# Pooled output maps multiplied between the second tile's projection blocks, half of their copies on VectorE, and transposes placed one block later

### Which function is being tuned?

```python
hn = rmsnorm(h, norm_mix_g[0])
z = hn @ even_w_in[0]                            # 1536 columns: u, v, zb
u, v, zb = gelu(z[..., :512]), gelu(z[..., 512:1024]), z[..., 1024:]
ya = mixer_a(u, v, ...)                          # u * (W_s norm(v) + b)
pooled = trailing_means(zb) - zb                 # windows 2, 4, 8, 16
yb = einsum("bsgc,gcd->bsgd", pooled, b_w_pool[0]) * b_scale[0]
h = h + concatenate([ya, yb]) @ even_w_out[0]
h = h + swiglu(rmsnorm(h, norm_ffn_g[0]), gate, up, down)
# layer 1: combined projection, mixers C and D, projection, residual, swiglu
```

### What was edited?

The products of the first `out0` unit are put behind block 0 of tile 1's `z`, those of the second behind block 1. The first unit's copies stay on ScalarE, the second's go to VectorE, with a semaphore each. The last `pooling` moves behind the halo block of the output projection. The first two tiles' transposes after the output projection, and the first tile's after the feed-forward part, each move one block further back, the last of them between the steps of the feed-forward projection that follows.

```diff
 # TensorE
+        two = [use(), use()]
         for t in range(2):
             for b in blocks_of(t):
                 z(t, b, pos, view)
+                if t == 1 and b < 2:
+                    fold(b, two[b][0], two[b][1][0])
         release(S.ps, ("z", 1, NB - 1))
-        two = [use(), use()]
-        pooling()
-        for half, (pos, (view,)) in enumerate(two):
-            fold(half, pos, view)
         for k, b in enumerate(out_even(0, two)):
-            if k > 1:
-                tr(0, 1, blocks_of(0)[k - 2])
+            if k == 0:
+                pooling()
+            if k > 2:
+                tr(0, 1, blocks_of(0)[k - 3])
         for b in out_even(1, two):
-            if b < 2:
-                tr(0, 1, b + 2)
-            if b > 1:
-                tr(1, 1, b - 2)
+            if b < 3:
+                tr(0, 1, b + 1)
+            else:
+                tr(1, 1, 0)
         release(S.ps, ("o0", 1, NB - 1, 1), 2)
-        tr(1, 1, 2)
         for fc in ffn_up(0, 0):
-            if fc == 1:
-                tr(1, 1, 3)
+            if fc < 3:
+                tr(1, 1, fc + 1)
...
         for k, b in enumerate(ffn_down_by_block(0, 0, 1)):
-            if k > 1:
-                tr(0, 2, blocks_of(0)[k - 2])
-        tr(0, 2, 2)
+            if k > 2:
+                tr(0, 2, blocks_of(0)[k - 3])
         for fc in ffn_up(0, 1, range(1)):
-            if fc == 0:
-                tr(0, 2, 3)
+            if fc < 3:
+                tr(0, 2, fc + 1)
 # ScalarE: zs(t), and the copies tr_copy moved as the transposes are
                 left = t, b
+                if t == 1 and b == 0:
+                    fold(unit_views(3)[0])
...
         pooling(*left)
-        for half in range(2):
-            fold(half, unit_views(3 + half)[0])
 # VectorE, behind the spatial products of both tiles
+        for g in range(4):
+            group = ("fold", 1, g)
+            w.wait_ge(S.ps, group)
+            e.tensor_copy(out=unit_views(4)[0][:, 4 + g, :], in_=bank(group)[:]).then_inc(*S.folded[1].up(g))
+            empties(group, S.folded[1], g)
```

More of the change, by code:

```diff
@@ L310, in build @@
     S.pooled = signal("pooled")
-    S.folded = signal("map_folded")
+    S.folded = [signal(f"map_folded{i}") for i in range(2)]
     S.wpool = signal("wpool_scaled")
@@ L557, in out_even @@
                 w.wait_ge(S.pooled, (t, b))
-                w.wait_ge(S.folded, (1, 3))
+                w.wait_ge(S.folded[0], 3)
+                w.wait_ge(S.folded[1], 3)
                 out_block("o0", t, b, mix_of(t), ecols(t, b), two)
@@ L862, in pooling, with fold @@
             empties(("pl", t, b), S.pooled, (t, b))
-        def fold(half, view):
+        def fold(view):
             for g in range(4):
-                group = ("fold", half, g)
+                group = ("fold", 0, g)
                 w.wait_ge(S.ps, group)
-                e.activation(out=view[:, 4 + g, :], in_=bank(group)[:], func=AF.Copy).then_inc(*S.folded.up((half, g)))
-                empties(group, S.folded, (half, g))
+                e.activation(out=view[:, 4 + g, :], in_=bank(group)[:], func=AF.Copy).then_inc(*S.folded[0].up(g))
+                empties(group, S.folded[0], g)
         def zs(t, left=None):
@@ L980, in act_program @@
             square(0, 1, b0[k])
-            if k > 1:
-                tr_copy(0, 1, b0[k - 2])
+            if k > 2:
+                tr_copy(0, 1, b0[k - 3])
         for b in range(NB):
-            if b < 2:
-                tr_copy(0, 1, b0[b + 3])
             square(1, 1, b)
-            if b > 1:
-                tr_copy(1, 1, b - 2)
-        tr_copy(1, 1, 2)
+            if b < 3:
+                tr_copy(0, 1, b + 1)
+            else:
+                tr_copy(1, 1, 0)
         for fc in ffn_up(0, 0):
-            if fc == 1:
-                tr_copy(1, 1, 3)
+            if fc < 3:
+                tr_copy(1, 1, fc + 1)
         for k in range(len(b0)):
             square(0, 2, b0[k])
-            if k > 1:
-                tr_copy(0, 2, b0[k - 2])
-        tr_copy(0, 2, 2)
+            if k > 2:
+                tr_copy(0, 2, b0[k - 3])
         for fc in ffn_up(0, 1, range(1)):
-            if fc == 0:
-                tr_copy(0, 2, 3)
+            if fc < 3:
+                tr_copy(0, 2, fc + 1)
         in_odd(0, False)
@@ L1603, in use @@
                     if u[1] == "out0":
-                        w.wait_ge(S.folded, (int(u[3] > 0), 3))
+                        w.wait_ge(S.folded[int(u[3] > 0)], 3)
                     e.dma_start(out=kept_d[u].ap(), in_=ring[s][:, 0:unit_size(u)]).then_inc(*S.keep[s].up(pos))
```

### Where does the old version spend its time?

One profiled execution on the slowest core, in us unless ns is written; L12 is line 12 of the kernel. 1 busy time (PEld: TensorE's weight loads), 2 busy tenths in 40 slices (PEclk: granted clock), 3 DMA queues, 4 the chain that ended last, 5 costly groups with the idle time before them and its releaser, 6 DMA issues.

```text
span 2650.3 us, 38040 instructions; the slowest of 8 cores (2640.5 to 2650.3 us)
## 1 busy us (share of the span) xinstructions
PE 2572.5 (97%) x13030; PEld 1230.6 (46%) x13030; DVE 1586.1 (60%) x2378; ACT 685.6 (26%) x1183; POOL 338.5 (13%) x548
## 2 busy tenths in 40 slices
PE   6899998999999999999999999999999999999998
PEld 3484644444444444444444444444444444444443
DVE  5523886754568554784638837487366855479632
ACT  4422214222132221322223212222123222131221
POOL 3101003101011011100101111201111001010100
PEclk9999999999999999999999999999999999999999
DMA  9698996997479764853647545465546646463352
GB/s 220 143 209 178 219 238 169 189 226 217 157 204 216 217 213 156 249 172 135 238 152 218 185 163 195 154 237 166 189 180 197 206 153 214 158 195 138 137 183 103
DMA packets 151724, 496.17 MB, mean 187 GB/s; under 512 B 85200, under 2 KB 85584, under 8 KB 108400
## 3 DMA queue, kind: packets, MB, share of 16 engines
q1 hardware_dynamic: 136848, 406.90, 45.2%
q0 software_dynamic: 14688, 86.83, 17.9%
HBM read 482.98 MB, written 63.96 MB: 206 GB/s over the span
## 4 chain that ended last, share of the span: by engine, by line
PE 90%; DMA 6%; DVE 2%; issue 1%; ACT 1%; POOL 0%; SPq 0%; DVEq 0%; ACTq 0%; POOLq 0%
PE ps L452 54%; PE ps L615 20%; PE ps L460 12%; DMA kept<-sb_wr 4%; DMA sb_wr<-w_units 2%; PE ps L641 1%; PE ps L444 1%; DMA sb_h<-x 1%; DVE sb_h L1122 0%; DVE sb_hnt L1059 0%; DVE sb_h L1119 0%; PE ps L504 0%; PE ps L488 0%; ACT sb_hnt L802 0%; POOL sb_rsd L1401 0%
## 5 line engine op out<-in xcount | busy, mean ns | idle before, releaser
L452 PE MATMUL ps<-sb_hA,sb_wr 128*128 128x512 bf16 (+1 forms) x4160 | 834.5, 362 | 0.8 <-DVE sb_h L1122 0.8
L452 PE MATMUL ps<-sb_hB,sb_wr 128*128 128x512 bf16 (+1 forms) x3200 | 691.9, 378 | 11.7 <-DMA sb_wr<-w_units 7.9
L1172 DVE SCALAR_TENSOR_TENSOR sb_acc<-sb_hc,sb_cw,sb_acc 128x512 f32<-128x512 bf16 x960 | 670.5, 751 | 0.0
L452 PEld LDWEIGHTS ps<-sb_hA,sb_wr 128*128 128x128 bf16 x4160 | 406.4, 98 | 420.1 <-issue 3.2
L615 PE MATMUL ps<-sb_wr,sb_actT 128*128 128x512 bf16 x2612 | 573.3, 380 | 4.2 <-DVE sb_h L1122 3.4
L452 PEld LDWEIGHTS ps<-sb_hB,sb_wr 128*128 128x128 bf16 x3200 | 311.4, 98 | 384.4 <-issue 18.3
L1135 DVE TENSOR_TENSOR sb_actT<-ps,sb_Fall 128x512 bf16<-128x512 f32 (+2 forms) x376 | 246.4, 656 | 343.9 <-PE ps L452 327.6
L886 ACT ACTIVATE sb_Fall<-ps 128x512 f32<-128x512 f32 (+2 forms) x376 | 214.1, 571 | 888.8 <-PE ps L452 668.6
L1122 DVE TENSOR_TENSOR sb_h<-ps,sb_h 128x512 f32<-128x512 f32 x256 | 164.0, 685 | 425.7 <-PE ps L615 344.4
L615 PEld LDWEIGHTS ps<-sb_wr,sb_actT 128*128 128x128 bf16 x2612 | 254.5, 98 | 312.2 <-issue 11.8
L802 ACT ACTIVATE sb_hnt<-sb_h 128x1024 bf16<-128x1024 f32 x161 | 168.8, 1050 | 345.2 <-DVE sb_h L1122 339.8
(11 more groups left out here) (118 smaller groups left out, 1125.6 us busy)
## 6 DMA issues: line engine op xcount, KB each, us to landing
sb_wr<-kept SPq DMA_DIRECT2D x240, 1024.0 KB, 6.5
sb_wr<-w_units POOLq DMA_DIRECT2D x53, 1024.0 KB, 15.5
sb_wr<-kept SPq DMA_DIRECT2D x52, 896.0 KB, 4.7
kept<-sb_wr SPq DMA_DIRECT2D x36, 1024.0 KB, 14.6
sb_g<-grow SPq DMA_DIRECT2D x38, 512.0 KB, 9.6
sb_h<-x SPq DMA_DIRECT2D x33, 512.0 KB, 11.2
out<-sb_h POOLq DMA_DIRECT2D x28, 512.0 KB, 3.6
sb_wr<-w_units POOLq DMA_DIRECT2D x10, 896.0 KB, 12.8
```

Of the source, the lines that this page charges most:

```text
L452: i = e.matmul(p[:, 0:n], view[:, k, oc * 128:(oc + 1) * 128], src[:, k, seg[0]:seg[1]], start=k == 0, stop=k == KC - 1)
L1172: e.scalar_tensor_tensor(out=acc[:, c, :], in0=src, scalar=col, in1=acc[:, c, :], op0=ALU.mult, op1=ALU.add).then_inc(*S.tap.up((t, c, j)))
```

### What were the times without the change?

| What | us |
|---|---|
| time, median of 3 runs | 3097.11 |
| time, lowest and highest of these runs | 2656.76, 3138.09 |
| time of the profiled execution | 2651.84 |
| its span, slowest core | 2650.3 |
| its spans over the 8 cores | 2640.5 to 2650.3 |
| TensorE (PE) busy | 2572.5 (97%) |
| VectorE (DVE) busy | 1586.1 (60%) |
| ScalarE (ACT) busy | 685.6 (26%) |

### What was expected?

TensorE was taken to set the pace, its idle gaps on the path to the end. Gains of 3.0 + 8.2 + 1.7 = 12.9 us, of which 11 us expected at the end, gave 2644 us, range 2631 to 2657 us.

### What happened to the run time?

Change in run time: -0.63%.

| What | before | after |
|---|---|---|
| time, lowest to highest of the runs compared, us | 2654.97 to 2656.76 (2 runs) | 2636.87 to 2642.93 (4 runs) |
| time of the profiled execution, us | 2651.84 | 2638.73 |
| its span, slowest core, us | 2650.3 | 2637.2 |
| its spans over the 8 cores, us | 2640.5 to 2650.3 | 2627.9 to 2637.2 |
| TensorE busy, us | 2572.5 | 2567.2 |

The ratio of the times is 0.9937, with an interval of 0.9913 to 0.9961: faster by 0.63%, some 17 us, and by 10 to 23 us with the interval. The two profiled executions differ by 13.1 us. Two further runs of before, at 3097 and 3138 us, were in a slower state that some executions here fall into, and are left out of the comparison.

What follows compares the result with a forecast made beforehand.

Steps and rivals of the forecast that it cites:

- Products between the z blocks hide their copies and give 3.0 us: Output projection's halo block: pooled products placed between z blocks hide their copies behind later z blocks, removing 3.0 us of waiting.
- The copies need two engines: Pooled products' eight copies, 4.02 us on ScalarE alone, were to hide behind later z blocks, four on each of two engines.
- A block in front of each transpose removes 8.2 us of waiting: Transposes waiting for VectorE's norm: a block of work before each outlasts the longest wait, removing 4.8 and 3.4 us.
- The dip of TensorE's clock (0.70 granted for 5.7 us) follows from idle time and gives back 1.7 us: Behind the 3.2 us gap: if the clock dip followed from the idle time before it, about 1.7 us more return.
- forecast sum of 12.9 us: Total gain where the change acts: 3.0 for copies, 8.2 for transposes, 1.7 for the clock dip.
- Not all need reach the end; the 3.3 us of the second feed-forward half may be lost waiting for weights, so 11 us of the 12.9: Transfers at their limit from 175 us: 3.3 us gained at second feed-forward half may be lost; 11 us gain expected.
- From 11 us of gain to 2644 us: Whole kernel: 11 us gain against the profiled execution's time and the lowest timed run, giving 2644 us.
- New waits on weights and a lower clock behind them (2668 us): Strongest way to a slower kernel: TensorE, ahead of saturated transfers, waits on weights with lower clock behind, ending near 2668 us.

### Why was the prediction right in its mechanism and short in its size?

Main cause. The kernel is faster by 0.63% (0.39 to 0.87) because TensorE, on the path throughout this part, no longer stops for other engines. Before, on the slowest core, it waited 3.0 us for the copies of the pooled products, 4.8 us for two halo transposes (one behind the output projection, one behind the feed-forward part) and 3.4 us for two block transposes in the same two places; in the changed kernel, its one wait between 60 and 290 us is 0.7 us that was there before. By the median over the 8 cores this puts TensorE 12.5 us ahead at the first columns of layer 1, and 11.8 us are left at the end of the profiled execution.

- *Products between the z blocks hide their copies and give 3.0 us:* right. With this part alone the halo block started 3.8 us sooner and the kernel was 4.8 us faster (2.4 to 7.4). Of the further 0.8 us, 0.5 was a wait for the last `z` block's copy, which the halo block now covers, and 0.3 is only order, as the last pooled block's products now come behind the halo block. The Trainium skill, in Perfetto Trace Analysis, Optimization Strategy, says that interleaving stretches with different limits may help; this case agrees, as the 3.0 us wait for copies that had a stretch to themselves is gone.
- *The copies need two engines:* the prediction counted four on each, and for TensorE it did not matter. With all eight on ScalarE they ended 2.0 us before the halo block needed them, and TensorE reached layer 1's columns within 0.1 us of the changed kernel.
- *A block in front of each transpose removes 8.2 us of waiting:* right. With the transposes moved alone, all four waits were gone. With the two behind the feed-forward part put back (1.6 and 1.7 us of waiting), TensorE reached layer 1 3.4 us later.
- *The dip of TensorE's clock (0.70 granted for 5.7 us) follows from idle time and gives back 1.7 us:* right for the slowest core, the one profiled before the forecast, and only for it. On the other seven cores of the kernel before, the dip (0.66 to 0.71 granted from 88 to 93 us) came behind the wait for the copies and ahead of a wait for VectorE, which it shortened from 3.2 us to 1.5 to 2.0, so that it cost at most 0.4 us. Their gain at layer 1 is 11.3 to 13.4 us, where the slowest core gained 13.7. That the forecast sum of 12.9 us lies near the median core's 12.5 owes something to luck: it counts 1.7 us that most cores never lost, and leaves out gains such as the 0.5 us above.
- *Not all need reach the end; the 3.3 us of the second feed-forward half may be lost waiting for weights, so 11 us of the 12.9:* this is the step that failed, a term that was mis-sized. The forecast took off 1.9 us; the slowest core lost 0.6 (13.1 of 13.7 us were left at the end) and the median core 0.7. With the transposes behind the feed-forward part put back, the median time was 5.0 us above the changed kernel's, and 2.9 us above that of the kernel with all copies on ScalarE, which was timed in the same set (1.6 us by the median core's spans): at least half of that gain reached the end, and most of it by the median times. About 1 us is given back at the layer norm's sums, where GpSimd's queue stands behind a load.
- *From 11 us of gain to 2644 us:* here the forecast fell short again. 11 us below the profiled execution (2651.84 us) are 2640.8, and below the lowest timed run known then (2656.76) 2645.8; 2644 lies between, and is only 7.8 us below the profiled execution, whose counterpart came out 13.1 us lower. The median time of the changed kernel is 2638.48 us, inside the range of 2631 to 2657. The ratio rests on two runs of before and is worth 10 to 23 us; against the 15 runs of before that were timed later the median times differ by 14.1 us.
- *New waits on weights and a lower clock behind them (2668 us):* did not come. TensorE's waits on weights over the whole span came to 8.8 us on the slowest core, against 7.9 before.

The parts add: 1.8 parts in a thousand for the products alone and 2.5 for the transposes alone make 4.3, and all together with the copies on ScalarE was 4.8 (3.5 to 6.0). What remains open is where 1 to 2 us come and go between 400 and 760 us from run to run, among waits on weights of 1 to 4 us each, and with it whether VectorE's half of the copies is worth anything at the end.

### What carries over to other kernels?

Where two neighbouring stretches have different limits and no need of each other's result, mixing their instructions in each engine's order can hide the one behind the other without removing any work; look first for a wait in which the engine that sets the pace has nothing at all to do. An instruction that waits for a chain of other engines belongs at least as far behind its cause as that chain is long, and no further back than its reader allows. Before counting a clock dip as a loss, look at every core: here it cost 1.7 us where no wait stood behind it, and at most 0.4 us where one did.

### What did the runs show of the hardware?

The drop of TensorE's clock is not a fixed answer to a wait. With only the products moved, all eight cores waited 2.47 to 2.48 us at the same transpose, and five then ran at the lower level (0.50 granted between 96 and 99 us on core 2, which is 1.2 of 2.4 GHz) while three kept the full clock; the 16 products behind took 5.30 us on core 2 and 3.61 on core 5. The Trainium skill, in TensorE: Matmul & The Clock Gate, Part 1, says that the array's clock is gated to half after idling; the 0.50 agrees with the level, and the split among cores shows that a like wait need not bring it.

Four copies of 128 by 512 elements each, from the f32 product banks to bf16 weights, took 2.07 us back to back on ScalarE and 2.48 us on VectorE, or 0.52 and 0.62 us each.
